# The experts' output product: one f32 product, or three of fp32r parts

### What is the reference?

```python
def moe_ffn(h, router_w, router_b, w_in, w_out):
    ...
    for e in range(N_EXPERTS):                  # 16 experts, top 2 per token
        gu = t @ w_in[e]                        # t 512 x 1024, w_in[e] 1024 x 768
        act = jax.nn.silu(gu[:, :D_EXPERT]) * gu[:, D_EXPERT:]      # 384 wide
        y = y + gates[:, e:e + 1] * (act @ w_out[e])                # w_out[e] 384 x 1024
    return y.reshape(B, S, D)

for layer in range(2):
    x = x + mixer(...)                          # hybrid attention, then spatial gating
    x = x + memory_xattn(...)
    x = x + moe_ffn(rmsnorm(x, norm_ffn[layer]), router_w, router_b, moe_w_in[layer], moe_w_out[layer])
```

### What was edited?

The turned activations and the second matrix are kept as an fp32r part and an fp32r remainder each, and the output product is hi x hi, hi x lo and lo x hi, 18 products of 512 columns. ACT copies to the first parts, DVE subtracts for the remainders; the split of the second matrix has one buffer per part and stands last in each block's order on both engines. The memory of layer 0's keys and values is handed back ahead of the experts instead of behind them, to make room.

```diff
--- before.py
+++ after.py
@@ -2537,13 +2537,14 @@
         hx_hi, hx_lo = ([m.sb(t, f"{nm}_hx_{s}{j}", [P, KD, P], F32R) for j in range(2)] for s in ("hi", "lo"))
         sg = m.sb(t, f"{nm}_silu", [P, DE])
         au = m.sb(t, f"{nm}_act", [P, DE])
-        auT = m.sb(t, f"{nm}_actT", [P, CO, P])
+        auT_hi, auT_lo = (m.sb(t, f"{nm}_actT_{s}", [P, CO, P], F32R) for s in ("hi", "lo"))
+        wo_hi, wo_lo = (m.sb(t, f"{nm}_wo_{s}", [P, CO, D], F32R) for s in ("hi", "lo"))
         ix = m.sb(t, f"{nm}_ix", [P, 2], I32)
         wi_used = [m.psem(f"{nm}_wi_used{q}") for q in range(CI)]
         stored = [m.sem(f"{nm}_stored{j}") for j in range(2)]
-        (wo_used, h_turned, h_hi, h_lo, silued, multiplied, a_turned, aT_out, y_act, y_dve, ix_set, passed) = (
+        (wo_used, h_turned, h_hi, h_lo, silued, multiplied, a_turned, aT_hi, aT_out, y_act, y_dve, ix_set, passed, wo_his, wo_los) = (
             m.psem(f"{nm}_{s}") for s in ("wo_used", "h_turned", "h_hi", "h_lo", "silued", "multiplied",
-                                          "a_turned", "aT_out", "y_act", "y_dve", "ix_set", "passed"))
+                                          "a_turned", "aT_hi", "aT_out", "y_act", "y_dve", "ix_set", "passed", "wo_his", "wo_los"))
 
         L = NE - 1
 
@@ -2628,19 +2629,21 @@
                         ins = pe.transpose(act_ps[:, f * P:(f + 1) * P], au[:, f:DE:CO], m.ident[:, :])
                     ins.then_inc(a_turned, 1)
 
-                def outputs(j):
+                def outputs():
                     for f in range(CO):
-                        for n in range(2):
-                            ins = pe.matmul(y_ps[n][:, :], auT[:, f, :], wo[j][:, f, n * GC:(n + 1) * GC], start=f == 0, stop=f == CO - 1)
+                        for term, (x, wt) in enumerate(((auT_hi, wo_hi), (auT_hi, wo_lo), (auT_lo, wo_hi))):
+                            for n in range(2):
+                                ins = pe.matmul(y_ps[n][:, :], x[:, f, :], wt[:, f, n * GC:(n + 1) * GC],
+                                                start=f == 0 and term == 0, stop=f == CO - 1 and term == 2)
                     ins.then_inc(wo_used, 1)
 
                 def outputs_of(b):
                     pe.wait_ge(aT_out, b + 1)
-                    pe.wait_ge(w.wo_in[b % 2], 16 * (b // 2 + 1))
+                    pe.wait_ge(wo_los, b + 1)
                     if b:
                         pe.wait_ge(y_act, b)
                         pe.wait_ge(y_dve, b)
-                    outputs(b % 2)
+                    outputs()
 
                 def turn_tokens_of(b):
                     pe.wait_ge(w.hx_in[b % 2], 16 * (b // 2 + 1))
@@ -2677,10 +2680,10 @@
                     pe.wait_ge(multiplied, i + NE)
                     turn_activations()
                     pe.wait_ge(aT_out, i + NE)
-                    pe.wait_ge(w.wo_in[1], i * 16 + 16 * (NE // 2))
+                    pe.wait_ge(wo_los, i + NE)
                     pe.wait_ge(y_act, i + L)
                     pe.wait_ge(y_dve, i + L)
-                    outputs(1)
+                    outputs()
 
             @block.scalar
             def _(act):
@@ -2693,7 +2696,16 @@
                     act.activation(sg[:, :], gate_ps[:, 0:DE], ACT.Silu).then_inc(silued, 1)
 
                 def copy_activations():
-                    act.activation(auT[:, :, :], act_ps[:, 0:DE].rearrange("p (f t) -> p f t", f=CO), ACT.Copy).then_inc(aT_out, 1)
+                    act.activation(auT_hi[:, :, :], act_ps[:, 0:DE].rearrange("p (f t) -> p f t", f=CO), ACT.Copy).then_inc(aT_hi, 1)
+
+                def split_out(j):
+                    act.activation(wo_hi[:, :, :], wo[j][:, :, :], ACT.Copy).then_inc(wo_his, 1)
+
+                def split_out_of(b):
+                    act.wait_ge(w.wo_in[b % 2], 16 * (b // 2 + 1))
+                    if b:
+                        act.wait_ge(wo_used, b)
+                    split_out(b % 2)
 
                 def finish(j):
                     act.activation(y[:, j, 0:GC], y_ps[0][:, :], ACT.Copy).then_inc(y_act, 1)
@@ -2704,6 +2716,7 @@
                         act.wait_ge(stored[b % 2], 16 * (b // 2))
                     finish(b % 2)
                     if b + 2 < L:
+                        act.wait_ge(wo_los, b + 1)
                         w.load_out(act, b + 2, wo[b % 2])
 
                 w.load_out(act, 1, wo[1])
@@ -2730,6 +2743,7 @@
                         keep_tokens(b % 2)
                     act.wait_ge(a_turned, b + 1)
                     copy_activations()
+                    split_out_of(b)
                 with act.Fori(0, rest(act)) as i:
                     e = expert(act, i)
                     for q in range(CI):
@@ -2739,6 +2753,7 @@
                     act.wait_ge(wo_used, i + L)
                     act.wait_ge(stored[0], i * 16 + 16 * (NE // 2 - 1))
                     finish(0)
+                    act.wait_ge(wo_los, i + L)
                     act.dma_start(wo[1][:, :, :], w.w_out[bass.ds(e * DE, DE), :].rearrange("(p f) d -> p f d", p=P)).then_inc(w.wo_in[1], 16)
                     act.wait_ge(wi_used[CI - 1], i + NE)
                     silu()
@@ -2746,6 +2761,9 @@
                     keep_tokens(1)
                     act.wait_ge(a_turned, i + NE)
                     copy_activations()
+                    act.wait_ge(w.wo_in[1], i * 16 + 16 * (NE // 2))
+                    act.wait_ge(wo_used, i + L)
+                    split_out(1)
                 n = rest(act)
                 act.wait_ge(wo_used, n + L)
                 act.wait_ge(stored[1], 16 * (NE // 2 - 1))
@@ -2761,6 +2779,15 @@
 
                 def multiply():
                     dve.tensor_tensor(au[:, :], up_ps[:, 0:DE], sg[:, :], ALU.mult).then_inc(multiplied, 1)
+
+                def keep_activations(count):
+                    dve.wait_ge(aT_hi, count)
+                    dve.tensor_tensor(auT_lo[:, :, :], act_ps[:, 0:DE].rearrange("p (f t) -> p f t", f=CO), auT_hi[:, :, :],
+                                      ALU.subtract).then_inc(aT_out, 1)
+
+                def split_out(j, count):
+                    dve.wait_ge(wo_his, count)
+                    dve.tensor_tensor(wo_lo[:, :, :], wo[j][:, :, :], wo_hi[:, :, :], ALU.subtract).then_inc(wo_los, 1)
 
                 def finish(j):
                     dve.tensor_copy(y[:, j, GC:D], y_ps[1][:, :]).then_inc(y_dve, 1)
@@ -2791,6 +2818,8 @@
                     if b + 2 < NE:
                         dve.wait_ge(h_hi, b + 3)
                         keep_tokens(b % 2)
+                    keep_activations(b + 1)
+                    split_out(b % 2, b + 1)
                 with dve.Fori(0, rest(dve)) as i:
                     for q in range(CI):
                         dve.wait_ge(w.wi_his[q], i + NE)
@@ -2802,6 +2831,8 @@
                     multiply()
                     dve.wait_ge(h_hi, i + NE + 1)
                     keep_tokens(1)
+                    keep_activations(i + NE)
+                    split_out(1, i + NE)
                 n = rest(dve)
                 dve.wait_ge(wo_used, n + L)
                 dve.wait_ge(stored[1], 16 * (NE // 2 - 1))
@@ -2838,7 +2869,7 @@
                                              in1=m.x[:, j % T, :], op0=ALU.mult, op1=ALU.add).then_inc(added, 1)
 
 
-def moe(m, layer, first, o, o_ctx):
+def moe(m, layer, first, o, o_ctx, kv_ctx):
     nm = f"moe{layer}"
     h_dram = m.nc.dram_tensor(f"{nm}_h", [S, D], F32).ap()
     y_dram = m.nc.dram_tensor(f"{nm}_y", [2 * S, D], F32).ap()
@@ -2850,6 +2881,7 @@
             w = Experts(m, c2, layer)
             o_ctx.close()
             moe_front(m, layer, w, slots, wgt, meta, h_dram, first, o)
+            kv_ctx.close()
             moe_experts(m, layer, w, slots, meta, h_dram, y_dram)
         moe_combine(m, layer, w, wgt, y_dram)
 
@@ -2893,9 +2925,7 @@
                 o_ctx = ExitStack()
                 o = m.split_pair(o_ctx, f"x{layer}_o", side="right")
                 cross_attend(m, f"x{layer}_at", qT, kT, v, *o, kv.back if layer else None)
-            moe(m, layer, at[f"xo{layer}"], o, o_ctx)
-            if layer == 0:
-                right[0].close()
+            moe(m, layer, at[f"xo{layer}"], o, o_ctx, right[layer])
         store_x(m, out)
 
 
```

### What did one profiled run look like?

The page is one execution under the profiler, slowest core; times in us unless marked ns, Lnnn a source line. Parts: engine busy times, 40 slices in busy tenths (PEclk is TensorE's granted clock), DMA queues, the critical chain, the costliest instruction groups (busy, mean ns, idle before and its releaser), DMA issues. The chain is left out here.

```text
span 1794.6 us, 19043 instructions
## 1 busy us (share of the span) xinstructions
PE 1514.5 (84%) x7481; PEld 1207.5 (67%) x7481; DVE 892.7 (50%) x1247; ACT 707.3 (39%) x1105; POOL 150.6 (8%) x172
## 2 busy tenths in 40 slices
PE   5689698879999893899995699797988894999992
PEld 4577566667777472888883588676877473888872
DVE  3156547575544525566653422743244435666653
ACT  3221355375333412555542333432133432555540
POOL 1000011200000000111101000503000000111110
PEclk9899789989999997899998799898999995999996
DMA  6523021023422053799983242213211133899964
GB/s 181 83 73 97 2 96 48 1 94 118 170 80 71 1 213 135 252 353 362 349 313 144 83 152 94 70 47 132 94 67 51 38 152 143 304 356 355 353 240 182
DMA packets 106874, 275.96 MB, mean 154 GB/s; under 512 B 37649, under 2 KB 40098, under 8 KB 101922
## 3 DMA queue, kind: packets, MB, share of 16 engines
q1 hardware_dynamic: 70818, 203.16, 32.1%
q10 hardware_dynamic: 26464, 54.79, 9.1%
q0 software_dynamic: 9504, 16.80, 2.5%
HBM read 267.31 MB, written 25.17 MB: 163 GB/s over the span
## 5 line engine op out<-in xcount | busy, mean ns | idle before, releaser
L185 DVE TENSOR_TENSOR w_lo<-w_stage,w_hi 128x2048 fp32r<-128x2048 f32 (+2 forms) x48 | 112.0, 2345 | 308.3 <-ACT w_hi L175 291.3
L175 ACT ACTIVATE w_hi<-w_stage 128x2048 fp32r<-128x2048 f32 (+2 forms) x48 | 86.4, 1812 | 338.1 <-PE bank L234 220.6
L2634 PE MATMUL bank<-e_wo,e_actT 128*128 128x512 f32 x384 | 170.4, 593 | 3.5 <-ACT e_actT L2696 3.5
L2517 DVE TENSOR_TENSOR e_wi_lo<-e_wi,w_hi 128x1536 fp32r<-128x1536 f32 x60 | 105.5, 1758 | 78.5 <-ACT w_hi L2513 78.5
L2634 PEld LDWEIGHTS bank<-e_wo,e_actT 128*128 128x128 f32 x384 | 72.2, 190 | 80.8 <-issue 78.9
L2513 ACT ACTIVATE w_hi<-e_wi 128x1536 fp32r<-128x1536 f32 x60 | 89.4, 1489 | 74.2 <-PE bank L2623 47.1
L2517 DVE TENSOR_TENSOR e_wi_lo<-e_wi,w_lo 128x1536 fp32r<-128x1536 f32 x60 | 105.5, 1758 | 16.5 <-ACT w_lo L2513 16.3
L2513 ACT ACTIVATE w_lo<-e_wi 128x1536 fp32r<-128x1536 f32 x60 | 89.0, 1483 | 17.2 <-PE bank L2623 17.2
L2623 PE MATMUL bank<-e_wi_lo,e_hx_hi 128*128 128x384 f32 x256 | 87.1, 340 | 0.0
L2622 PE MATMUL bank<-e_wi_lo,e_hx_hi 128*128 128x384 f32 x256 | 87.0, 340 | 0.0
L193 ACT ACTIVATE w_hi<-w_stage 128x2048 fp32r<-128x2048 f32 x26 | 49.6, 1912 | 85.1 <-PE bank L234 62.1
(11 more groups left out here) (490 smaller groups left out, 3840.9 us busy)
## 6 DMA issues: line engine op xcount, KB each, us to landing
e_wi<-in_moe_w_in SPq DMA_DIRECT2D x128, 768.0 KB, 6.0
e_wo<-in_moe_w_out ACTq DMA_DIRECT2D x30, 1536.0 KB, 9.4
w_stage<-in_x_wkv SPq DMA_DIRECT2D x16, 1024.0 KB, 5.2
w_stage<-in_sg_w_in SPq DMA_DIRECT2D x16, 1024.0 KB, 5.4
w_stage<-in_hyb_w_in SPq DMA_DIRECT2D x10, 1024.0 KB, 5.3
w_stage<-in_x_wq SPq DMA_DIRECT2D x8, 1024.0 KB, 5.0
w_stage<-in_x_wo SPq DMA_DIRECT2D x8, 1024.0 KB, 5.9
w_stage<-in_sg_w_out SPq DMA_DIRECT2D x8, 1024.0 KB, 5.0
```

The source lines that it names most:

```text
L175: act.activation(self.w_hi[h][:, :, :cols], self.stage[h][:, :, :cols], ACT.Copy)\
L185: dve.tensor_tensor(self.w_lo[h][:, :, :cols], self.stage[h][:, :, :cols], self.w_hi[h][:, :, :cols], ALU.subtract).then_inc(self.lo_done[ ...
L2517: dve.tensor_tensor(self.lo[q][:, :, :], self.raw[q][:, :, :], self.hi[q], ALU.subtract).then_inc(self.wi_los[q], 1)
L2634: ins = pe.matmul(y_ps[n][:, :], auT[:, f, :], wo[j][:, f, n * GC:(n + 1) * GC], start=f == 0, stop=f == CO - 1)
```

### How fast was the old version?

| | before |
|---|---|
| median of 3 runs | 1797.41 us (1796.53 to 1797.42) |
| profiled execution | 1796.38 us, span 1794.6 us, mean granted clock 0.917 |
| PE / PEld busy | 1514.5 / 1207.5 us |
| DVE / ACT busy | 892.7 / 707.3 us |
| HBM read / written | 267.31 / 25.17 MB |

### Faster or slower?

Run time went up by 0.59%.

The kernel after takes 1807.7 us (median of 5 runs, 1805.42 to 1809.2) against 1797.41 us: ratio 1.0059, 95% interval 1.0046 to 1.0072, slower by 10.3 us. The profiled executions have spans of 1805.3 and 1794.6 us.

A forecast was written before the change was run, and what follows sets the result against it. The prediction took TensorE, never idle in the steady part, as the bound before, and nearly full transfers as the limit after. 1797.4 - 15 (steady gain) + 21 (exposed splits) = 1803 us, range 1785 to 1815.

The forecast's parts named there:

- a gain of 15 us in the steady part of the experts' stage: Steady part of the experts' stage: 0.55 us gained per expert over 28 experts, taken as 15 us.
- a loss of 21 us in the last two blocks of each layer: Last fixed and looped expert: the split is exposed, 5.3 us twice per layer, 21 us in both layers.
- 6.5 us are exposed, less 1.2 us of shorter product: 5.3 us, twice per layer, 21 us: Each layer's last two experts: ACT's 3.0 us then DVE's 3.5 us of splitting delay the output product, which is shorter.
- for some microseconds: Each layer's last two experts: TensorE idling there may lower its clock for some microseconds; no size in the sum.
- the transfers allow a block every 14.3 us: Steady part: transfers already busy 0.96 of the time, so 0.96 x 14.84 = 14.3 us per expert.
- The DMA share of 0.94 to 0.98: Steady part before the change: transfers busy 0.98 at 354 GB/s, 0.94 to 0.97 beside it, read as nearly full.
- 1.2 us less TensorE work per expert: Output product of each expert: f32 at 5.3 us replaced by 18 fp32r products at 0.23 us, 4.1 us.
- 13.65 us: Steady part: time per expert that TensorE alone would allow after the change, against 14.84 us before.
- the case that TensorE sets the period: Steady part, strongest rival: transfers speed up, 13.65 us per expert, 34 us gained against 21 lost, 1784 us; chance of faster 0.26.
- DVE at some 13.5 us per block: Steady part: DVE, with the added splits, comes to about 13.5 us per expert, still under the period.

### Why was the prediction right in its direction and mis-sized in two terms?

The prediction was 1803 us, slower, as the sum of a gain of 15 us in the steady part of the experts' stage and a loss of 21 us in the last two blocks of each layer. Measured were 1807.7 us, against 1797.4 us before. In the traces the gain was 20.2 us and the loss 27.3 us. That the sum came so close is in part luck: the two terms, a gain and a loss, were both foretold too small, by 5.2 and 6.3 us, and these errors nearly cancel in the sum; most of the 4.7 us between 1803 and 1807.7 is a loss of 3.6 us elsewhere, which the prediction didn't have.

**The main cause: the split of the second matrix stands in the open at the end of each layer.** In a steady block ACT's and DVE's parts of the split (2.79 and 3.39 us) run beside TensorE's first product of the next block. The last fixed block and the looped block have no such product to hide behind: ACT starts when the activations are copied, DVE when ACT is done, TensorE waits for both. The waits of the two output products there rose from 0.73 and 1.01 us to 6.82 and 7.06 us, and with TensorE's clock behind them the two blocks took 36.9 and 36.7 us instead of 23.1 in each layer: 27.3 us in all. With the f32 product put back in these two blocks alone and everything else left as changed, the kernel took 1778.7 us: the 23.1 us came back in both layers, and the kernel was 1.0% faster than before the change. With the looped block's load and split moved ahead, beside its first product, its wait fell from 7.06 to 2.3 us and the kernel took 1797.5 us. The prediction named this mechanism.

**The step "6.5 us are exposed, less 1.2 us of shorter product: 5.3 us, twice per layer, 21 us", which priced this wait, was mis-sized by 6 us.** The exposure itself was right in size: 12.1 us a layer more waiting and about 2 us less product, so 10.0 us a layer where 10.6 were foretold. What the step left unpriced is the clock, of which it said only that it may fall "for some microseconds". Behind each of the four waits the fp32r products of 512 columns started 0.43 us apart, the lower clock level of 1.2 GHz, before they returned to 0.23 us. With the waits filled with products that nobody reads, the output products behind all four ran at 0.23 us from the start, and the two blocks took 33.1 us in each layer: 3.8 and 3.6 us a layer are clock, 7.3 us in all. The Trainium skill, page "TensorE: Matmul & The Clock Gate", Part 1, names these two states of the clock gate, with idleness bringing the lower one, and says that the place of the change shifts from run to run because the gate's watching isn't aligned with the kernel. The runs agree: the last output product of a layer waits 2.3 to 2.4 us with the matrix split only for a layer's first block, and with the looped block's split moved ahead; the clock fell behind that wait in both layers of the first kernel, and in one of the two layers of the second.

**The step that the transfers allow a block every 14.3 us was mis-sized as well, though less surely.** The DMA share of 0.94 to 0.98 in the kernel before was read as a nearly full pipe. But the blocks came 14.05 and 14.09 us apart (182.59 / 13 and 183.22 / 13), at 373 GB/s over 140 us where 354 had been moved, the share going only from 0.96 to 0.97. So 20.2 us were gained and not 15. In three other kernels with the same steady instructions the blocks came 14.06 to 14.33 us apart and the gain was 14.3, 17.4 and 19.5 us, so in one of them the estimate would have held; how much of the 5 us is the step's error and how much the spread of single executions stays open. What the runs refute is the reading of the share as room: it moved by 0.01 while the traffic rose by 5%. That the transfers are nonetheless what holds the blocks apart is shown: with most loads of the second matrix left out the blocks came exactly 13.82 us apart, with DVE at 92% of the time, and with the split left out of all blocks but a layer's first, and the loads kept, the 13 steady periods still took 182.5 and 181.2 us, where 13 x 13.82 are 179.7. The Trainium skill, page "DMA: Bandwidth & Descriptors", section "Bandwidth", puts a core's part of HBM at about 358 GB/s with both cores of a pair streaming, and reports up to 425 GB/s for one core alone. The trace is in line with the second: one core ran, and moved 384 GB/s in a stretch of 15 us, above the 358 and below the 425.

**The step "1.2 us less TensorE work per expert" came out at 1.03 us.** It took the f32 product at its busy time and the fp32r products at their spacing. Without the transfers' limit the period is 13.82 us against 14.85. The f32 product, 5.3 us by its busy time, held TensorE for 5.15 us from its first start to that of the next group (939.28 to 944.43 us), and 18 fp32r products at 0.229 us hold it for 4.12. So "13.65 us" as TensorE's own pace was 0.17 us too low, and the time named for the case that TensorE sets the period, 1784 us, becomes 1797.4 - 28.8 + 21 = 1790 us by the same sum. As to why six f32 products cost so much: the Trainium skill, page "FP8 and Floating Point Precision", section "TensorE Precision Notes", says that true fp32 takes four passes through the array. The trace comes near: 5.15 / 6 = 0.86 us for an f32 product of 512 columns against 0.23 us for one in fp32r, 3.7 times.

**That DVE at some 13.5 us per block stays under the period held.** With the split added to the kernel before and its f32 product kept, the blocks stayed 14.84 us apart, and only the last two of each layer paid (40.4 and 39.7 us instead of 23.1); that kernel took 1837.3 us.

**What stays open.** The stretches explain 27.3 - 20.2 = 7.1 us of a span that grew by 10.7 us. The other 3.6 us lie outside them; 2.6 us of these were there before the first product of layer 0's experts. One visible piece is the products that route the tokens of layer 0, 3.64 us instead of 1.92. They took 1.92 us in three of the eight traces and 3.64 us in five, and in layer 1 of the kernel before 3.64 us too, so this piece comes and goes without the change. Over all eight traces this rest took 1361.4 to 1370.1 us, and the kernel with the f32 product put back in two blocks had the smallest, with nearly all of the change in it. No run ties it to the change.

### What carries over to other kernels?

When work is moved to an engine with room, look at the first and the last turns of the pipeline and not only at the steady turn: whatever is hidden behind the next block's work stands in the open where there is no next block, and there the old way can simply be kept. Price a new wait of TensorE with its clock as well, here about 1.8 us for each wait of about 7 us. Don't read a DMA share near 1 as traffic at its limit: here a share of 0.98 stood beside 354 GB/s and beside 384 GB/s.

### What did the hardware show that was not expected?

- A wait of 2.3 to 2.4 us was enough to lose the clock in three cases of four, and in one kernel it fell behind the wait of 2.3 us in one layer and not in the other. Behind the waits of 0.73 and 1.02 us of the f32 product it was kept (5.4 us for the product, in both). Products of 512 columns were 0.43 us apart at the lower level and 0.23 us at the upper, and an f32 output product behind a 7 us wait took 6.8 to 8.4 us instead of 5.4.
- The transfers moved 384 GB/s at a busy share of 0.98 (775 to 790 us of the kernel after), where the kernel before moved 354 GB/s at 0.98: the same busy share carried 8% more bytes.
- Kernels with the same instructions in the steady part spread by several microseconds where the transfers hold the pace (182.6 to 186.2 us in layer 0), and not where TensorE does: 193.00 and 193.01 us in the two layers before the change, 193.01 twice with the split added to that kernel, and 179.66 twice with few loads of the second matrix.
